# A static rule for which expert rows VectorE adds, and a later load of the second half's input, in a fused encoder step

**Trace summary.** How to read it: one execution, slowest core, us unless ns; L and a number is a source line. 1 busy time by engine, 2 the same in 40 slices (tenths; PEclk the granted TensorE clock), 3 DMA queues, 4 the chain that set the end, 5 groups by cost and what they waited for, 6 DMA issues and landing times.

```text
span 2232.4 us, 24365 instructions
## 1 busy us (share of the span) xinstructions
PE 1921.6 (86%) x8066; PEld 1240.3 (56%) x8066; DVE 1492.2 (67%) x3393; ACT 845.4 (38%) x2325; POOL 641.0 (29%) x549
## 2 busy tenths in 40 slices
PE   8999988689977679999699869999998977777776
PEld 7888888456644457777466626565452632233221
DVE  4122553289877579649978766987768776776764
ACT  2520232154423157525453424446332343333332
POOL 0000000023424242222233323334433444444442
PEclk9999989889998899999889989999998999999989
DMA  6344412598999898988878999899999999999997
GB/s 218 120 153 151 150 38 86 206 369 321 364 417 415 323 367 329 392 276 318 321 280 328 375 412 415 318 352 359 410 373 412 420 398 422 422 421 421 421 385 304
DMA packets 131251, 724.48 MB, mean 325 GB/s; under 512 B 17408, under 2 KB 26112, under 8 KB 61248
## 3 DMA queue, kind: packets, MB, share of 16 engines
q0 software_dynamic: 78336, 570.46, 64.6%
q1 hardware_dynamic: 52176, 150.38, 18.5%
q10 hardware_dynamic: 624, 2.23, 0.3%
HBM read 713.99 MB, written 8.50 MB: 324 GB/s over the span
## 4 chain that ended last, share of the span: by engine, by line
PE 52%; DMA 21%; DVE 17%; ACT 6%; issue 4%; POOL 1%; DVEq 0%; POOLq 0%; ACTq 0%
DMA arena<-in_uv,arena 16%; PE ps L1005 16%; PE ps L699 11%; PE ps L953 8%; DVE arena L1842 6%; PE ps L880 4%; DMA arena<-in_w_out 2%; PE ps L904 2%; PE ps L831 2%; PE ps L830 2%; DVE arena L1706 1%; PE ps L821 1%; DVE arena L1857 1%; DMA arena<-in_w_a 1%; ACT arena L1383 1%
## 5 line engine op out<-in xcount | busy, mean ns | idle before, releaser
L1422 POOL DMA_INDIRECT arena<-in_uv,arena x544 | 639.8, 1176 | 1422.8 <-PE ps L1005 835.0
L1005 PE MATMUL ps<-arena 128*128 128x512 f32 (+1 forms) x1716 | 835.3, 624 | 141.9 <-ACT arena L1383 141.6
L1842 DVE CUSTOM_DVE_ANT_0 arena<-arena 128x1024 f32<-128x1024 f32 x544 | 659.4, 1221 | 252.4 <-DMA arena<-in_uv,arena 250.3
L1005 PEld LDWEIGHTS ps<-arena 128*128 128x128 f32 (+1 forms) x1716 | 305.8, 191 | 527.1 <-issue 298.1
L1397 ACT ACTIVATE gelu_d<-dots 128x2 f32<-128x2 f32 x272 | 55.5, 204 | 857.2 <-DVE dots L1842 856.6
L953 PE MATMUL ps<-arena 128*128 128x294 f32 (+1 forms) x1152 | 292.4, 414 | 21.0 <-issue 18.0
L953 PEld LDWEIGHTS ps<-arena 128*128 128x128 f32 x1152 | 220.5, 192 | 96.0 <-issue 26.7
L699 PE MATMUL ps<-arena 128*128 128x256 f32 x1152 | 250.5, 380 | 3.0 <-DVE arena L1445 3.0
L699 PEld LDWEIGHTS ps<-arena 128*128 128x128 f32 x1152 | 219.5, 191 | 33.4 <-issue 3.5
L880 PEld LDWEIGHTS ps<-arena 128*128 128x128 f32 x1024 | 134.1, 204 | 39.2 <-DMA arena<-in_w_a 11.2
L880 PE MATMUL ps<-arena 128*128 128x128 f32 (+1 forms) x1024 | 137.4, 295 | 20.6 <-DMA arena<-in_w_a 8.6
(11 more groups left out here) (262 smaller groups left out, 1823.3 us busy)
## 6 DMA issues: line engine op xcount, KB each, us to landing
arena<-in_stream SPq DMA_DIRECT2D x144, 512.0 KB, 3.7
arena<-in_w_a SPq DMA_DIRECT2D x32, 512.0 KB, 8.1
arena<-in_w_out SPq DMA_DIRECT2D x32, 512.0 KB, 11.0
arena<-in_w_q SPq DMA_DIRECT2D x32, 512.0 KB, 8.0
arena<-in_uv,arena POOLq DMA_INDIRECT x544, 11.1
spill<-arena SPq DMA_DIRECT2D x48, 80.0 KB, 5.7
arena<-spill SPq DMA_DIRECT2D x2, 1920.0 KB, 16.6
arena<-in_x_t SPq DMA_DIRECT2D x8, 272.0 KB, 4.2
```

The lines of the kernel that those rows point to most:

```text
L1005: mm = pe.matmul(ps[0:L, half, :], diag[on_pe(k) % NDIAG][:, 0:L], ring[k % SLOTS][:, D + half * 512:D + (half + 1) * 512], start=False, s ...
L1422: pool.indirect_dma_start(out=ring[kk % SLOTS], out_offset=None, in_=a["uv"], in_offset=bass.IndirectOffsetOnAxis(ap=idx[:, kk:kk + 1], ax ...
L1842: ins = dve.tensor_tensor_reduce(ring[s][:, 0:D], ring[s][:, 0:D], n2p if t == NTILE else n2[t % 2], 1.0, 0.0, ALU.mult, ALU.add, dots[k / ...
```

**Old kernel.**

- time, median of 3: 2235.18 us (2234.21 to 2235.19)
- profiled execution: 2234.21 us, span 2232.4 us
- TensorE busy: 1921.6 us (86%)
- VectorE busy: 1492.2 us (67%)
- ScalarE busy: 845.4 us (38%)
- GpSimd busy: 641.0 us (29%)
- mean DMA rate: 325 GB/s
- chain that ended last, by engine: PE 52%, DMA 21%, DVE 17%, ACT 6%, issue 4%

**Task.**

```python
n = rmsnorm(x); proj = n @ w_in                    # combined projection
o, S = gated_delta_rule(q, k, v, g, beta, S0)      # 8 heads of 128, chunked
mix = sigmoid(ga) * (o_a @ w_branch_a) + sigmoid(gb) * (o_b @ w_branch_b)
x = x + mix @ w_out
# PEER, per block of 128 tokens: top 16 of 16 x 16 candidates of each head
u = take(u_tab, e)                                 # e: (128 tokens, 128 experts)
act = gelu(einsum('nkd,nd->nk', u, xb)) * gate
out = einsum('nk,nkd->nd', act, take(v_tab, e))
y = rmsnorm(x + out, final_g)
```

**Change tried.** Rows on VectorE are now those from 92 to 238 that are neither among the first eleven of a block nor a multiple of 4: 102 rows instead of 115. The rows that leave VectorE are 19 of rows 53 to 91 (odd ones), 15 of rows 92 to 160 (multiples of 4), and 21 of rows 329 to 361; the rows that come to it are 33 of rows 163 to 206 and 9 of rows 210 to 238. And the load of `NG`, with the clearing of its gaps, moves from stage `BT[1] + 32`, after the last query matmul of block 1, to stage `BG`, after the copy of that block's scores.

```diff
         def on_dve(k):
 
-            s = stage_at(k)
-            if k % P <= 10 or s < BT[1] or s >= stages:
-                return False
-            if BG <= s < BG + 87:
-                return True
-            tail_at = [s - b for b in BT if 0 <= s - b < 33]
-            return bool(tail_at) and (k % 2 == 1 or s >= BT[3] and KC <= tail_at[0] < 2 * KC)
+            return 92 <= k < 239 and k % P > 10 and k % 4 != 0
...
-                yield BT[1] + 32
-                sp.wait_ge(tw_used, chunk_done(1, CH_KEYS - 1))
+                yield BG
+                sp.wait_ge(sc_copied, 2)
                 sp.wait_ge(n_spilled, 16)
                 sp.dma_start(NG[:, :, HIST:HIST + N1], a["spill_n"][:, :, 0:N1]).then_inc(ng_in, 16)
...
-                yield BT[1] + 32
-                dve.wait_ge(tw_used, chunk_done(1, CH_KEYS - 1))
+                yield BG
+                dve.wait_ge(sc_copied, 2)
                 dve.memset(NG[:, :, 0:HIST], 0.0)
```

**Estimate beforehand.** Each phase was bounded by its fullest engine or DMA. Terms of +4, +21, -5, +16, 0, +18 and +3 made +57 us, taken as +47 for overlap: 2282 us, 8 in 10 between 2252 and 2312.

**Outcome.** Slower: a run takes 1.7% more time than it did.

The kernel with the change takes 2271.88 us (median of 4, 2268.05 to 2275.50) against 2234.69 us before on the same chip: a ratio of 1.0167, 95% interval 1.0149 to 1.0184, so 37 us slower. The profiled execution took 2277.48 us, its span is 2275.7 us.

The account below looks back on a forecast made before the run.

Parts of the forecast that it names:

- TensorE's relief: Delta rule of block 2: moving 33 rows to VectorE drops TensorE's work from 135 to about 78 us.
- The term of the delta rule: Delta rule of block 2: VectorE rises by 42 to 159 us, longer than the 141 it had: plus 16 us.
- the other side of the forecast: Ring slack, DMA-bound tails and TensorE's relief in the delta rule win time: 2225 us; faster given 0.07.
- The last tail: Last tail: 21 rows take TensorE to 146 of 126 us, DMA queue never regains the time: plus 18 us.
- The step that failed: Projection of the second token half: 12 rows in its TensorE-bound part, plus 21 us; fewer VectorE rows afterwards, minus 5.
- the later load: Projection's input load, issued after the score copy: some 17 us long, ending 2 to 5 us later: plus 3 us.
- The first tail: Tail of block 1: 19 rows raise TensorE by 33 to 130 of 131 us: plus 4 us for order.
- The shading: Whole kernel: row order lets part of the plus 57 us overlap, so plus 47 is taken.

**Why the prediction was right in its direction, and where its terms were wrong.**

**The main cause, as forecast: VectorE became the limit of the delta rule of block 2.** The forecast said that 33 row additions of 1.28 us there would take VectorE to 159 us of work and cost 16 us. In the trace after, VectorE was busy 157 of 165 us, and that phase gave 22 of the 38 us that the two traces differ by behind the first row. With those 33 rows moved and nothing else, the kernel took 2258.2 us, 22 us more than before (ratio 1.0096); with the same 33 instructions narrowed to 8 columns, the phase (here rows 162 to 206) went back from 169.1 to 144.9 us, against 146.3 before the change. So it is the time of the additions on VectorE, which was busy 122.6 of 124.9 us from row 172 to row 206, and not their order or the number of waits. TensorE's granted clock was 0.80 there instead of 1.00 (a mix of 1.2 and 2.4 GHz), and TensorE had gaps: it was busy 78 of 125 us. The clock is a follower here: with the narrowed additions it was 0.87, still below 1.00, and the phase was shorter than before the change. The Trainium skill, page "TensorE: Matmul & The Clock Gate", Part 1, says that the gate drops the array to 1.2 GHz when it has been idle. The traces agree: the clock was 1.00 where TensorE was 99% busy and 0.80 where it was 63% busy.

**TensorE's relief was over-counted.** The forecast let its work in that phase fall by 33 x 1.72 us, from 135 to 78 us; in the trace after it was 111 us. From the first to the last matmul of the delta rule itself, 30 rows fewer (52 us by their price) lowered TensorE's busy time by 27 us, as what stayed on it became dearer at the lower clock: the row matmuls took 849 ns in the mean instead of 596. That did no harm to the sum, as VectorE set the time. The window and these matmuls (count | busy us, mean ns of one | idle before), before and after:

```profile
1112.81:1251.17 138.36, 132.38 (x672) 92.36 (x673) 114.76 (x266) 68.76 (x191) 45.59 (x40) 0.94 0.84 310
...
L1005 PE MATMUL ps<-arena 128*128 128x512 f32 x160 | 75.3, 596 | 0.0
```
```profile
1122.09:1277.90 155.81, 104.91 (x552) 84.04 (x552) 148.37 (x293) 59.37 (x159) 55.73 (x40) 0.80 0.73 269
...
L999 PE MATMUL ps<-arena 128*128 128x512 f32 x40 | 28.3, 849 | 0.8 <-ACT arena L1377 0.8
```

**The term of the delta rule was 6 us too small, since it spread VectorE's work evenly.** The forecast compared 159 us of work with a stretch of 141, as if VectorE could fill it. The stretch opens with some 40 us in which TensorE and VectorE take turns (VectorE 35.5 of 42.7 us busy even with the 33 rows). Behind it, before the change, TensorE was 99% busy and VectorE 88%: 13 us of slack. With the 33 rows on VectorE 26 additions fell into that window, and 91.7 us of work + 26 x 1.28 = 125.0 us is what it then took: 124.9 us instead of 104.6. The same step explains a miss in testing: 11 rows moved to VectorE, which by the sums over the whole stretch should have won 4 to 10 us, changed nothing (ratio 1.0009), as VectorE was then 95% busy where it counts. TensorE's relief bought next to nothing by itself either, which also answers the other side of the forecast, where it was to win time: with 31 us of slack on TensorE and narrowed additions the phase was 1.4 us shorter than before; only with half of each dot product taken off VectorE as well did it fall, to 129.6 us. The two engines had been level.

**The last tail: right in mechanism, sized at 18 us, worth 11.** The forecast said that 21 rows given back to TensorE would take it from 110 to 146 us of work in a tail of 126 us that DMA had set, and that the full DMA queue behind it could not get the time back. With that part alone the kernel was 11 us slower (ratio 1.0048): TensorE 135 of 137 us busy, DMA share down from 1.01 to 0.97. Hardly any of it was caught up, as forecast: against the kernel before, and counted from row 328, the rows came 9 us later at row 367, 13 at row 400 and 10 at the last one. The forecast added each row's price to a busy time that held gaps at a low clock. With the gaps filled, the granted clock rose from 0.94 to 1.00, and TensorE's busy time rose by 29 us instead of 36. The row matmuls took 592 ns in the mean instead of 671, the 58 that it had before among them, which makes up some 5 of the 7 us (an estimate, 58 x 79 ns). Here is the tail from the first to the last matmul of the trunk's work in it, before and then with the rows back, as a window and as the matmuls that add expert rows:

```profile
1642.87:1764.30 121.43, 105.85 (x458) 61.65 (x456) 94.56 (x187) 32.08 (x92) 44.81 (x37) 0.94 1.01 414
...
L1005 PE MATMUL ps<-arena 128*128 128x512 f32 x58 | 31.6, 671 | 5.9 <-ACT arena L1383 5.9
```
```profile
1641.49:1778.43 136.94, 134.93 (x541) 74.88 (x540) 73.59 (x171) 39.82 (x118) 40.18 (x37) 1.00 0.97 381
...
L1007 PE MATMUL ps<-arena 128*128 128x512 f32 x141 | 64.8, 592 | 0.0
```

**The step that failed: the projection.** The forecast charged 12 rows x 1.72 = 21 us to its TensorE-bound part, plus 3 for the later load, and gave back 5 behind it. The whole of the change up to row 162, run alone, cost 0.03% (interval -0.11 to 0.17%), which is 0.7 us (-2.5 to 3.8). Two things were wrong. Only ten of the rows (91 to 124) came before row 138, where TensorE set the pace, and they cost 8 us there together with the load, not 17, since they filled part of TensorE's idle time (12.5 us before, 8.3 then; it had waited on the convolution, on ScalarE and on weights) and its work rose by 13 us and not by 17, at a granted clock of 0.98 instead of 0.96. And from row 138 to row 170 the kernel won 7.9 us back, so that the debt was repaid almost in full, where the forecast gave back 5. Behind row 150 or so VectorE had been busy 61 of 64 us, and there each addition fewer was worth 1.2 to 1.4 us; over all 32 rows six of them gave 8.1 us, a wait for a spill became 2.8 us shorter, and 3.1 us were lost again at row 145, where VectorE waited 3.4 us for ScalarE's copy. The waits of TensorE up to row 138, before:

```profile
...
PE ps L972 <- ACT arena L1279: 6.6, 3, 2.8
PE ps L972 <- DVE arena L1703: 3.3, 2, 2.7
PE ps L953 <- DMA arena<-in_stream: 2.6, 2, 1.9
```

The first tail cost about 1 us where 4 were forecast (TensorE was busy 121 of 132 us, not the 130 of the forecast: not yet full). The later load cost little, no more than the 3 us of the forecast, but not by its reckoning with a load of some 17 us. Before the change the load was issued at 721.6, took 31.7 us to land, so that it was there at 753.3, and TensorE began at 753.4. With only the changes up to row 162 it was issued at 740.4, 18.8 us later, and took 15.3 us, so TensorE began only 2.4 us later, of which 1.3 were already there at row 91. Why it landed faster was not tested.

**Why the total came close.** The sum was +57, shaded to +47, and the measured +37 has one large term gone (the projection with its load, 19 net, was about nothing), one too large (the last tail) and one too small (the delta rule). The shading by 10 us was a guess about overlap, not a reading; the overlap sat in one term that a trace of the kernel before could have shown, by asking where in the projection VectorE takes over. That the delta rule was sized too small and the other terms too large helped: the closeness of the total is in part luck.

**What to carry to other kernels.**

When work can go to either of two engines, compare their loads phase by phase and leave out the parts of a phase in which they take turns: the slack that counts is that of the window in which one of them is full. Here moving 11 rows brought the other engine to 95% there and won nothing. Work added to a TensorE with gaps raised its busy time by less than its price (29 us for 36), as the granted clock rose with it, and work taken away lowered it by less (27 us for 52 in the delta rule), as the clock fell. Once the gaps were gone TensorE set the time, and a stream of transfers that had been full gave little of that time back.

By the Trainium skill, page "Perfetto Trace Analysis", section "Identifying the Most-Contended Engine", occupancy is a fair measure of how close VectorE is to its roofline, while the matmul busy share is not one for TensorE, since pipelined matmuls look smaller in a trace. The runs agree for VectorE, which was 98% busy where it held the phase. For TensorE they show another reason to distrust its busy share: its matmuls last longer at the lower clock, so that 106 us "busy" in the last tail could take 21 rows priced at 36 us for 29 more.

**What the runs showed that was not expected.**

In the delta rule, TensorE relieved of 32 us of busy time next to a VectorE at 88% gained 1.8 us (104.6 to 102.8 us from row 172 to row 206; the 33 short additions made VectorE 4 us busier there). Two engines at 99% and 88% that feed each other were in effect one limit. A load that was issued 18.8 us later landed only 2.4 us later. The profiled runs differed by up to 5.2 us before the first row, in code that no kernel here changes; a difference of that size between two single profiles says nothing.
